# Order of heads in a recurrent layer's small matmuls, and two of its elementwise steps on other engines

### What does this kernel compute?

```python
def step(s, inp):                       # rwkv7_scan, one token
    rt, wt, kt, vt, at, bt = inp
    sa = jnp.einsum('bhij,bhj->bhi', s, at)
    s = s * wt[:, :, None, :] + sa[..., None] * bt[:, :, None, :] + vt[..., None] * kt[:, :, None, :]
    y = jnp.einsum('bhij,bhj->bhi', s, rt) if with_out else None
    return s, y
...
y_f, s_f = rwkv7_scan(r, decay[0], k_dir[0], v, a, b_dir[0], s_f, False, with_out)
y_b, s_b = rwkv7_scan(r, decay[1], k_dir[1], v, a, b_dir[1], s_b, True, with_out)
...
y = y_f + y_b                           # readout: normalised over 64, plus bonus, times gate, @ w_o
```

### What does the change do?

In chunk products, walk and readout each product is issued for head 0 and then head 1, where a head's products were issued together. VectorE writes both far masks straight from PSUM, in two buffers. The state decay is issued by ScalarE ahead of its copy of W.

```diff
-        "off32": (s64 // 32 == t64 // 32) & (s64 // 16 != t64 // 16),
-        "off64": s64 // 32 != t64 // 32,
...
+        blocks[f"ab{z}"] = np.concatenate([before & same, before & wide & ~same, before & ~wide], axis=1)
...
-        FAR = 6
+        OFF32, OFF64 = 6, 7
...
-            ((10, 11), 0, 4, 3, None),
+            ((10, 11), OFF32, 4, 3, None),
...
-            ((15, 16), 1, 4, 3, None),
+            ((15, 16), OFF64, 4, 3, None),
...
-                nc.vector.tensor_tensor(B[FAR][z], ab, blocks_of(cst(f"ab{z}")[:, 64:128]), ALU.mult)\
-                    .then_inc(*up(dve, ("read", ("near", f, z))))
+                for j, at in ((OFF32, 64), (OFF64, 128)):
+                    nc.vector.tensor_tensor(B[j][z], ab, blocks_of(cst(f"ab{z}")[:, at:at + 64]), ALU.mult)\
+                        .then_inc(*up(dve, ("read", ("near", f, z))))
...
-                if i == 6:
-                    pe.wait_ge(*when(("off32", f, z)))
-                if i == 8:
-                    pe.wait_ge(*when(("off64", f, z)))
+                if left in (OFF32, OFF64):
+                    pe.wait_ge(*when(("read", ("near", f, z))))
...
-                    for j, name in enumerate(("off32", "off64")):
-                        nc.gpsimd.tensor_tensor(B[j][z], B[FAR][z], blocks_of(cst(name)), ALU.mult)\
-                            .then_inc(*up(pool, (name, f, z)))
...
                     if c < 4:
                         nc.tensor.matmul(psum[r, b, 0:64], b_, R_[f % 3][z][r, c, :], start=True, stop=True)
-                        nc.tensor.matmul(psum[r, b, 64:192].rearrange("p (a t) -> p a t", a=2), k_,
-                                         RA[f % 3][z][r, :, c, :], start=True, stop=True)
                     else:
                         nc.tensor.matmul(psum[r, b, 128:192], k_, A_[f % 3][z][r, c, :], start=True, stop=True)
-                    nc.tensor.matmul(psum[r, b, 192:256], b_, cst("eye64")[r, :], start=True, stop=True)
-                    ins = nc.tensor.matmul(psum[r, b, 256:320], k_, cst("eye64")[r, :], start=True, stop=True)
+                if c < 4:
+                    for r in HH:
+                        nc.tensor.matmul(psum[r, b, 64:192].rearrange("p (a t) -> p a t", a=2), Kh[f % 2][z][r, s],
+                                         RA[f % 3][z][r, :, c, :], start=True, stop=True)
+                for r in HH:
+                    nc.tensor.matmul(psum[r, b, 192:256], Bh[f % 2][z][r, s], cst("eye64")[r, :], start=True, stop=True)
+                for r in HH:
+                    ins = nc.tensor.matmul(psum[r, b, 256:320], Kh[f % 2][z][r, s], cst("eye64")[r, :],
+                                           start=True, stop=True)
...
                     for r in HH:
                         if i:
                             nc.tensor.matmul(t[r], A_[f % 3][z][r, c, :], S[r, :], start=True, stop=False)
+                    for r in HH:
                         ins = nc.tensor.matmul(t[r], g_block(f, z, c, "KA")[r, :], VS[r, c, f, :],
...
+            if part == 0 and i not in (0, 7):
+                for z in range(2):
+                    c = WALK[z][i]
+                    act.wait_ge(*when(("S", f, i, z)))
+                    nc.scalar.activation(Sd[z], St[z][i % 2], ACT.Copy, scale=PC[f % 3][z][:, c:c + 1])\
+                        .then_inc(*up(act, ("S decayed", f, i, z)))
...
-                nc.gpsimd.tensor_scalar(Sd[z], St[z][i % 2], PC[f % 3][z][:, c:c + 1], None, ALU.mult)\
-                    .then_inc(*up(pool, ("S decayed", f, i, z)))
...
-            for h in HH:
-                for c in range(4):
+            for c in range(4):
+                for h in HH:
                     nc.tensor.matmul(psum[h, 4, 64 * c:64 * c + 64], Y[h, c, f, :], cst("eye64")[h, :],
                                      start=True, stop=True)
+                for h in HH:
                     ins = nc.tensor.matmul(psum[h, 4, 256 + 64 * c:320 + 64 * c], bonus[h, c, :],
```

More of the change, by code:

```diff
@@ L55, in constant_blocks @@
         same = s64 // 16 == t64 // 16
-        blocks[f"ab{z}"] = np.concatenate([(s64 > t64 if z == 0 else s64 < t64) & same,
-                                           (s64 > t64 if z == 0 else s64 < t64) & ~same], axis=1)
+        wide = s64 // 32 == t64 // 32
+        before = s64 > t64 if z == 0 else s64 < t64
+        blocks[f"ab{z}"] = np.concatenate([before & same, before & wide & ~same, before & ~wide], axis=1)
     sel = np.zeros((P, 4, P))
@@ L1870, in bidir_dual_stack @@
         B = [[chunks((hTf if j < 4 else region[0])[:, 1024 * (j % 4) + 512 * z:1024 * (j % 4) + 512 * z + 512])
-              for z in range(2)] for j in range(7)]
+              for z in range(2)] for j in range(8)]
         TT = [[chunks(scf[:, 1024 + 1024 * e + 512 * z:1536 + 1024 * e + 512 * z]) for z in range(2)] for e in range(2)]
@@ L2600, in slot_pool @@
             for tick in range(TICKS):
-                walk_pool(pool, f - 1, tick)
                 if tick == 5:
                     readout_pool(pool, f - 2)
-                inv_pool(pool, f, tick)
                 near_pool(pool, f + 1, tick)
```

### Where does the old version spend its time?

How to read it: one execution, slowest core, us unless ns; L and a number is a source line. 1 busy time by engine, 2 the same in 40 slices (tenths; PEclk the granted TensorE clock), 3 DMA queues, 4 the chain that set the end, 5 groups by cost and what they waited for, 6 DMA issues and landing times. The chain is left out here.

```text
span 3098.4 us, 55825 instructions
## 1 busy us (share of the span) xinstructions
PE 2870.9 (93%) x24736; PEld 2359.4 (76%) x24736; DVE 1746.8 (56%) x2732; ACT 1109.6 (36%) x1748; POOL 295.1 (10%) x389
## 2 busy tenths in 40 slices
PE   6999678999989989888989999999999999999999
PEld 3874447899965478888869899876799897455898
DVE  3335586656552287787465554566555553565554
ACT  3234214334320343443233343444533433144432
POOL 2320110000000022232200000000000000200000
PEclk9999788999999999999989999999999999999999
DMA  9334643555533010000145545533355554413353
GB/s 280 93 109 163 218 163 110 169 188 188 191 119 115 6 25 3 3 3 3 64 157 190 190 151 173 193 136 109 110 190 177 170 184 151 163 55 136 109 191 136
DMA packets 258170, 409.32 MB, mean 132 GB/s; under 512 B 18648, under 2 KB 111209, under 8 KB 257801
## 3 DMA queue, kind: packets, MB, share of 16 engines
q1 hardware_dynamic: 253832, 392.50, 37.5%
q0 software_dynamic: 4096, 13.25, 1.7%
HBM read 400.68 MB, written 2.95 MB: 130 GB/s over the span
## 5 line engine op out<-in xcount | busy, mean ns | idle before, releaser
L353 DVE TENSOR_TENSOR ring_parts<-ring,arena_parts 128x2048 fp32r<-128x2048 f32 x270 | 598.4, 2257 | 283.4 <-ACT arena_parts L346 281.0
L346 ACT CAST arena_parts<-ring 128x2048 fp32r<-128x2048 f32 x270 | 495.5, 1886 | 514.8 <-PE psum L2745 229.8
L2745 PE MATMUL psum<-arena_parts 128*128 128x256 f32 x2816 | 514.8, 286 | 2.4 <-DVE arena_parts L578 1.5
L2745 PEld LDWEIGHTS psum<-arena_parts 128*128 128x128 f32 x2816 | 444.4, 194 | 3.7 <-DVE arena_parts L578 2.5
L2745 PE MATMUL psum<-arena_parts,ring_parts 128*128 128x256 f32 x1408 | 401.8, 285 | 0.0
L390 PE MATMUL psum<-arena_parts 128*128 128x512 f32 x1024 | 326.9, 393 | 2.0 <-DVE arena_parts L578 2.0
L2745 PEld LDWEIGHTS psum<-arena_parts,ring_parts 128*128 128x128 f32 x1408 | 272.9, 194 | 0.0
L1778 PE MATMUL psum<-arena_parts 128*128 128x512 f32 x768 | 236.7, 389 | 0.0
L390 PEld LDWEIGHTS psum<-arena_parts 128*128 128x128 f32 x1024 | 193.9, 190 | 43.0 <-DVE arena_parts L578 2.7
L390 PE MATMUL psum<-ring_parts,arena_parts 128*128 128x512 f32 x560 | 219.6, 392 | 0.0
L1763 PE MATMUL psum<-arena_parts 128*128 128x256 f32 x896 | 163.3, 285 | 4.1 <-DVE ring_parts L353 4.1
(11 more groups left out here) (484 smaller groups left out, 5697.4 us busy)
## 6 DMA issues: line engine op xcount, KB each, us to landing
ring<-in_mlp_w SPq DMA_DIRECT2D x48, 2048.0 KB, 8.3
ring<-in_ada_w SPq DMA_DIRECT2D x24, 2048.0 KB, 8.1
ring<-in_ffn_pre_w_gu SPq DMA_DIRECT2D x44, 1024.0 KB, 7.1
ring<-in_ffn_post_w_gu SPq DMA_DIRECT2D x44, 1024.0 KB, 6.9
ring<-in_ffn_pre_w_down SPq DMA_DIRECT2D x8, 2048.0 KB, 8.0
ring<-in_xmem_wkv SPq DMA_DIRECT2D x8, 2048.0 KB, 8.0
ring<-in_ffn_post_w_down SPq DMA_DIRECT2D x8, 2048.0 KB, 7.8
ring<-in_ab_w_in SPq DMA_DIRECT2D x7, 2048.0 KB, 12.8
```

Of the source, the lines that this page charges most:

```text
L346: nc.scalar.copy(high_view(name)[:, k, :], raw_view(name)[:, k, :]).then_inc(*up(act, ("high", name, h)))
L353: nc.vector.tensor_tensor(low_view(name)[:, k, :], raw_view(name)[:, k, :], high_view(name).bitcast(F32)[:, k, :], ALU.subtract)\
L2745: ins = nc.tensor.matmul(psum[:, b, 256 * j:256 * j + 256], s[:, k, at:at + P], x_parts[q][:, k, :], start=(k == 0 and i == 0), stop=(k == ...
```

### How long did it take before?

| | value |
|---|---|
| median of 3 runs | 3099.3 us (3097.22 to 3100.62) |
| profiled execution, its own time | 3100.23 us |
| its span | 3098.4 us |
| mean granted clock | 0.958 |
| PE busy, whole span | 2870.9 us (93%) |
| DVE busy | 1746.8 us (56%) |
| ACT busy | 1109.6 us (36%) |
| POOL busy | 295.1 us (10%) |
| first and last start of the inverse's matmuls | 1085.2 and 1513.5 us |
| last start of a state decay on POOL | 1553.2 us |

### Did it help?

Run time went down by 1.4%.

| | before | after |
|---|---|---|
| median | 3099.04 us (3097.22 to 3100.62, 4 runs) | 3057.32 us (3055.32 to 3062.1, 4 runs) |
| ratio | | 0.9863 (95% interval 0.9843 to 0.9882) |
| profiled execution, its own time and span | 3100.23, 3098.4 us | 3057.8, 3056.0 us |
| the eight slots: first to last start of the inverse's matmuls | 1085.2 to 1513.5 us | 1084.4 to 1472.7 us |

The kernel is 41.7 us faster. In the profiled executions 40 us of it lie in the eight slots (428.3 us before, 388.3 after), 5.0 us in each on average. The walk's tail behind them is no shorter.

What follows compares the result with a forecast made beforehand. TensorE's order of work was taken to set the eight slots' pace, sometimes waiting for VectorE's state. Terms of 0.55 + 1.3 + 0.8 - 0.7 + 0.5 gave 2.4 us a slot, 20 in all, about 16 kept: 3083 us, range 3067 to 3098.

Steps and rivals of the forecast that it cites:

- alternated heads start their records 29 ns apart: TensorE, readout and four-row chunk products: 32 alternated records start within about 0.93 us; savings 0.55 and 1.3 us a slot.
- credit for earlier results of the walk: Walk's W, S and Y: first result 0.1 to 0.2 us earlier, up to 2.4 us a slot, 0.8 credited.
- the term for VectorE: VectorE in each slot: added far masks cost 1.4 us, half charged, 0.7; fewer shared accesses credited 0.5 us.
- fewer shared accesses: GpSimd drops its decays and far masks, which may give VectorE 0.5 us a slot.
- the forecast's own sum of 20 us: Eight slots: 0.55 + 1.3 + 0.8 - 0.7 + 0.5 = 2.4 us per slot, times eight.
- lie off the path: GpSimd, busy 36 of 100 us in the eight slots: its decays and far masks were said not to be on the path.
- The decays: State decays moved to ScalarE in each slot: claimed to fit while TensorE forms W, with no cost charged.
- The rival ending: VectorE the true limit, masks paid in full, decays delay W's copies 0.2 us at seven hops: about 3108 us; slower 0.07.

### Why the kernel got 42 us faster where 16 were predicted

**The main cause** of the measured outcome is that the two GpSimd multiplies of the far masks are gone. With the far masks alone moved to VectorE the kernel took 0.9901 of its time, 31 us less; with the order of heads alone 0.9945, 17 us less. With the order already new, moving the masks took it from 0.9945 to 0.9859, 27 us; with the masks already moved, the new order took it from 0.9901 to 0.9859, 13 us. The masks are the larger part either way, and the two parts don't quite add up.

GpSimd's multiplies of 128x512 stretched VectorE's operations beside them, from mean times of 680 to 1617 ns, 663 to 1013 and 531 to 934, in the very ticks whose end the new state waits for. TensorE in turn waited 21.3 us for that state in the eight slots before and 6.9 us after; with the order alone it still waited 22.1, with the masks alone 5.1. With the multiplies put back, unused, the changed kernel's eight slots took 17.5 us longer, and with VectorE held up about equally long by two added operations of its own 17.0 us. By the ratios the whole launch rose by 24 and 21 us; in the profiled executions 12 and 11 us of the difference lie ahead of the slots, where nothing was changed and the granted clock was 0.93 against 0.94, so the figures of the slots are the ones to go by. The path thus runs from GpSimd's multiply over VectorE's queue to the new state, and from there to TensorE's product W that reads it. These 17.5 us are less than what removing the multiplies took out of the slots, 25.4 us with the old order and 29.0 with the new; one reason is that the third operation stayed short when they were put back (579 ns, not 934), the rest isn't isolated.

**The forecast that alternated heads start their records 29 ns apart** was right. The readout fell from 1.48 to 0.95 us (0.93 forecast), the four-product chunk from 0.74 to 0.56 (0.58 forecast), and chunks of three products, forecast to gain nothing, took about 0.35 us with both orders. With some credit for earlier results of the walk the order was put at 2.65 us a slot, 21 us, of which a part would be lost to waits; alone it measured 17 us. The credit for the walk was not measured by itself. The Trainium skill, TensorE: Matmul & The Clock Gate, section Part 3: Packing small matmuls, says that a weight load overlaps matmuls in flight only where their row groups differ. The trace agrees: one head's records start 58 ns apart, alternated ones 29.

**The step that failed is the term for VectorE.** It charged 0.7 us a slot for the added masks and credited 0.5 us for "fewer shared accesses", so the moves between engines came out as nothing; they measured 26 us. The credit was a guess, and no operation was read for it. In the trace VectorE's three stretched operations became 23.7 us shorter in the eight slots, about 3.4 us in each of the seven slots in which they run, seven times the credit. The signs stood in the profile before: three operations of 128x512 with mean times of 1617, 1013 and 934 ns among others of the same size at 680. The charge was about right: 5.6 us over the layer, while TensorE's wait for the transpose that stands behind the added masks grew from 1.8 to 8.3 us. With 23.7 us in place of the 4 credited, the forecast's own sum of 20 us would have come to about 39, an estimate; 41.7 was measured.

**That GpSimd's multiplies "lie off the path"** was right of their results and wrong of their cost. Nothing waited for what they wrote, and they still set the pace, because they slowed an engine that does lie on the path. The Trainium skill, SBUF — State Buffer, section Who interferes with whom, says that a VectorE instruction with two SBUF inputs contends with a GpSimd instruction that reads SBUF, and calls the lock on their shared ports exclusive. The trace before agrees: the product issued at 1380.69 us ended at 1382.45, 0.55 us behind the multiply that ended at 1381.90, and products reading PSUM and one SBUF operand took 0.67 to 0.69 us in the ten cases with a multiply beside them. Read beside these rows, with 680 ns as the undisturbed time of all three operations, the removal would have been priced at some 3 us of VectorE's time a slot, an estimate.

**The decays** were forecast to fit on ScalarE while TensorE forms W. They do: with them put back on GpSimd the changed kernel's ratio was 0.9859 against 0.9863. GpSimd's long spans for them, 0.7 us in the mean, cost nothing that could be measured.

**The rival ending**, slower because VectorE is the true limit, had the right engine and the wrong sign: VectorE did limit these ticks, and the change relieved it by more than the masks added.

**The granted clock** carries part of both effects. It was 0.96 in the eight slots before, 0.98 after, 0.99 with the masks alone and 0.93 with the order alone; the part below 1.0 is time at 1.2 GHz, added up 31, 17, 7 and 55 us. In the two places read, the clock fell around a long wait of TensorE: after the 2.96 us wait for the state that ended at 1387.22 us in the kernel before it was 0.50 from 1389 to 1391. The same 32 records took 1.92 us at 1.2 GHz and 1.10 at 2.4, so 24 us less at 1.2 GHz is worth about 10 us, an estimate; with the masks alone that and 13 us less of waits make up most of the 25.4 us that the slots lost. These clocks are each of one profiled execution. The two contrasts on the changed kernel don't rest on it inside the slots: 0.98 as it is, 0.97 and 0.98 with VectorE slowed, and TensorE's waits in them are 15 and 17 us longer, which is nearly all of 17.5 and 17.0.

### What carries over to other kernels?

Read the mean time of every VectorE group against others of the same shape before pricing an engine's work as free: operations of one size that take twice as long beside GpSimd are a cost that no wait of VectorE's shows. Price a change in an in-order engine by what stands next in its queue: 19.2 us added ahead of a result on the path cost 17, and masks added ahead of a transpose that TensorE needs showed up as waits for it. Two small matmul streams in different quarters of the array are best issued in turn, and the gain is read off the start times of the records.

### What did the runs show of the hardware?

- GpSimd's multiplies of 128x512 float32 (1.4 us each) stretched VectorE's SBUF-to-SBUF product from 680 to between 1477 and 1758 ns, and left products with a PSUM operand at 0.67 to 0.69 us. In the same execution the other two operations took 0.65 and 0.53 us wherever no multiply ran beside them, and up to 1.48 and 1.47 us where one did.
- GpSimd's decays of 128x64 stretched VectorE little by themselves: with them as the only such work on GpSimd the three operations took 683, 665 and 532 ns. With the multiplies alone put back the scalar operation took 579 ns in the mean; with both on GpSimd 934. The multiplies also lay elsewhere: in the case shown for before the operation began 0.09 us behind the first multiply of a pair and took 1.46 us, and with the multiplies alone it began in the midst of four in a row and took 0.63. Whether it is the place or the decays that makes the difference isn't isolated.
- TensorE's clock in the changed kernel fell to 1.2 GHz at the end of a wait of 2.47 us for ScalarE's copy of U (granted clock 1.00 from 1336 to 1338 us, 0.76 to 1340, 0.50 to 1342, 1.00 again from 1343):

```profile
1339.49 0.48 PE L2473 MATMUL psum<-arena,ring 64*64 64x64 f32 x4 [2.47 <-ACT sc L2513]
...
1340.40 1.92 PE L2367 MATMUL psum<-ring,hT 64*64 64x64 f32 x32
...
1343.67 1.10 PE L2367 MATMUL psum<-ring,hT 64*64 64x64 f32 x32
```

The same 32 records take 1.92 us there and 1.10 us three microseconds later.
